# Contracting over the rows in use, turning BK in halves, and pairing chunk and state products in an attention, convolution and RWKV-7 kernel

**Profiler page.** How to read it: one execution, slowest core, us unless ns; L and a number is a source line. 1 busy time by engine, 2 the same in 40 slices (tenths; PEclk the granted TensorE clock), 3 DMA queues, 4 the chain that set the end, 5 groups by cost and what they waited for, 6 DMA issues and landing times.

```text
span 1671.4 us, 31408 instructions
## 1 busy us (share of the span) xinstructions
PE 1585.9 (95%) x12656; PEld 1413.0 (85%) x12656; DVE 799.7 (48%) x1368; ACT 621.5 (37%) x1135; POOL 530.1 (32%) x235
## 2 busy tenths in 40 slices
PE   7999998989999999999999999999999989999896
PEld 6878877989999999999989888888889867777764
DVE  4443453564314141285444643232415799556655
ACT  5556555353323231242223533232314443433321
POOL 3222220224444444214432244444441244450020
PEclk9999998999999999999999999999999999999998
DMA  5111110223222322223222223232322122200001
GB/s 192 52 51 41 56 56 15 77 76 99 92 89 93 98 89 89 76 69 106 90 88 65 81 96 100 89 100 89 101 88 77 63 89 87 87 19 3 3 26 50
DMA packets 35401, 125.66 MB, mean 75 GB/s; under 512 B 3920, under 2 KB 4048, under 8 KB 35280
## 3 DMA queue, kind: packets, MB, share of 16 engines
q1 hardware_dynamic: 35280, 123.90, 23.0%
HBM read 121.79 MB, written 2.10 MB: 74 GB/s over the span
## 4 chain that ended last, share of the span: by engine, by line
PE 83%; DVE 11%; issue 3%; ACT 2%; DMA 1%; POOL 0%; DVEq 0%; ACTq 0%; SPq 0%
PE G L1418 66%; PE G L1692 3%; PE ST L1692 3%; PE PV L1562 2%; PE ST L1391 2%; PE PV L1692 1%; PE G L1534 1%; PE PO L1692 1%; DVE rstd L866 1%; DMA raw<-weights_dram 1%; PE PO L1547 1%; DVE acc L1322 1%; DVE wlo L905 1%; PE ST L1534 1%; DVE t L1172 0%
## 5 line engine op out<-in xcount | busy, mean ns | idle before, releaser
L462 POOL TENSOR_TENSOR wlo<-raw,whi 128x1024 fp32r<-128x1024 f32 x209 | 506.8, 2426 | 1098.8 <-ACT whi L511 658.7
L1418 PE MATMUL G<-xh,whi 128*128 128x258 f32 (+3 forms) x1504 | 374.1, 311 | 14.0 <-DVE t L1011 6.9
L1418 PE MATMUL G<-xl,whi 128*128 128x258 f32 (+3 forms) x1504 | 360.1, 302 | 0.0
L1418 PE MATMUL G<-xh,wlo 128*128 128x258 f32 (+3 forms) x1504 | 358.0, 301 | 0.0
L1418 PE MATMUL G<-ah,whi 128*128 128x256 f32 (+2 forms) x1024 | 279.2, 314 | 4.7 <-DVE al L1147 2.9
L1418 PEld LDWEIGHTS G<-xh,whi 128*128 128x128 f32 x1504 | 245.7, 191 | 38.2 <-issue 19.4
L1418 PE MATMUL G<-ah,wlo 128*128 128x256 f32 (+2 forms) x1024 | 277.3, 312 | 0.0
L1418 PE MATMUL G<-al,whi 128*128 128x256 f32 (+2 forms) x1024 | 277.2, 311 | 0.0
L521 ACT ACTIVATE whi<-raw 128x1024 fp32r<-128x1024 f32 x112 | 118.8, 1060 | 419.0 <-PE G L1418 414.6
L1418 PEld LDWEIGHTS G<-xl,whi 128*128 128x128 f32 x1504 | 245.5, 190 | 10.7
L1418 PEld LDWEIGHTS G<-xh,wlo 128*128 128x128 f32 x1504 | 246.3, 190 | 9.7
(11 more groups left out here) (310 smaller groups left out, 2044.9 us busy)
## 6 DMA issues: line engine op xcount, KB each, us to landing
raw<-weights_dram SPq DMA_DIRECT2D x225, 512.0 KB, 3.6
hres<-xT_dram SPq DMA_DIRECT2D x8, 264.0 KB, 6.8
out_dram<-hres SPq DMA_DIRECT2D x8, 256.0 KB, 2.1
con<-consts_dram SPq DMA_DIRECT2D x1, 512.0 KB, 8.3
mat<-mats_dram SPq DMA_DIRECT2D x1, 512.0 KB, 9.1
con<-consts_dram SPq DMA_DIRECT2D x1, 392.0 KB, 6.3
vec<-vecs_dram SPq DMA_DIRECT2D x1, 203.0 KB, 2.6
```

Of the source, the lines that this page charges most:

```text
L462: nc.gpsimd.tensor_tensor(wlo[:, s], raw[:, s % 2], whi[:, s].bitcast(F32), ALU.subtract)\
L1418: last_of[0] = nc.tensor.matmul(to[:, p0:p1], wt[:, w, ws], xt[:, k, t0 - off:t1_ - off], start=k == 0 and q == 0, stop=k == KT - 1 and q ...
```

**Starting point.**

| | before |
|---|---|
| time, median of 3 | 1670.08 us (1669.62 to 1673.21) |
| profiled execution, its own time | 1673.21 us |
| its span | 1671.4 us |
| mean granted TensorE clock | 0.984 |
| TensorE busy | 1585.9 us (95%) |
| VectorE, ScalarE, GpSimd busy | 799.7, 621.5, 530.1 us |
| TensorE busy, 50 to 289 us (attention) | 225.68 of 239 us |
| TensorE busy, 1460 to 1671 us (recurrence and output projection) | 178.78 of 211 us |

**Reference program.**

```python
# attention: blocks of queries, the first of 16 (meta) rows, four of 128; keys 0..qe
for qs, qe in _query_blocks(L):
    s = jnp.einsum('bqhcd,bkhcd->bhcqk', q[:, qs:qe], k[:, :qe]).astype(jnp.float32) * scale
    ...
    a = (p[:, :, 0] - lam * p[:, :, 1]).astype(v.dtype)
    outs.append(jnp.einsum('bhqk,bkhe->bqhe', a, v[:, :qe]))
o = _rmsnorm(jnp.concatenate(outs, axis=1), subln_g) * (1.0 - lam_init)

# RWKV-7, 8 heads of 64, state 64 x 64 for each head
def step(state, inp):
    r_t, k_t, v_t, w_t, kk_t, a_t = inp
    sa = jnp.einsum('bhvk,bhk->bhv', state, -kk_t)
    state = (state * w_t[:, :, None, :]
             + sa[..., None] * (kk_t * a_t)[:, :, None, :]
             + v_t[..., None] * k_t[:, :, None, :])
    y_t = jnp.einsum('bhvk,bhk->bhv', state, r_t)
    return state, y_t
```

**Modification.** In attention the zero padding goes: no memsets, and the products of the meta block contract over their 16 rows in place of 128 (`keys` gives 16 for the first block of keys). In the recurrence the turning of BK is done in two steps, one head of the pair each, the first ahead of D4 and the second behind `td`, and the positions in JOIN follow the longer list. `from_state` and `from_chunk` become one function, `outputs`: the output of chunk c - 1 is computed, chunk product first, behind `u` of chunk c.

```diff
--- before.py
+++ after.py
@@ -326,6 +326,9 @@
         def queries(i):
             return (0, META) if i == 0 else (META + P * (i - 1), P)
 
+        def keys(i):
+            return [(0, META)] + [(META + P * j, P) for j in range(i)]
+
         def span(i):
             return META + P * i
 
@@ -371,8 +374,9 @@
 
 
         START = [("gram", 0), ("gram", 1), ("lm", 0), ("lm", 1)]
-        SYSTEM = [("rv", 0), ("D2", 0), ("D2", 1), ("D4", 0), ("y2", 0), ("D4", 1), ("y2", 1), ("at", 0), ("D8", 0),
-                  ("y3", 0), ("D8", 1), ("y3", 1), ("bk", 0), ("y4", 0), ("y4", 1), ("w", 0), ("td", 0), ("td", 1)]
+        SYSTEM = [("rv", 0), ("D2", 0), ("D2", 1), ("bk", 0), ("D4", 0), ("y2", 0), ("D4", 1),
+                  ("y2", 1), ("at", 0), ("D8", 0), ("y3", 0), ("D8", 1), ("y3", 1), ("y4", 0), ("y4", 1), ("w", 0),
+                  ("td", 0), ("td", 1), ("bk", 1)]
         SYSTEM += [(n, g) for n in ("ht", "z1", "z2", "z3") for g in range(2)] + [("q", 0), ("pt", 0)]
 
         UNDER = {("z2", 1): START[:1], ("z3", 1): START[1:2], ("pt", 0): START[2:]}
@@ -380,7 +384,7 @@
         CHAIN = [("u", 0)] + [(n, c + d) for c in range(NCH - 1) for n, d in (("s", 0), ("u", 1))]
         TAIL = CHAIN + [("y", 0), ("mu", 0), ("sq", 0), ("var", 0), ("sd", 0)] + [("norm", i) for i in range(7)]
 
-        JOIN = {"u": 4, "s": 4, "mix": 19, "y": 18}
+        JOIN = {"u": 5, "s": 5, "mix": 20, "y": 19}
 
         def woven():
 
@@ -626,7 +630,7 @@
                         post_squares(b0 + DOWN[c - 1], i, cols, *pre)
 
 
-            act.wait_ge(oss_set, 7)
+            act.wait_ge(oss_set, 3)
             nc.scalar.activation(warm[:], eps_t[:, 0:1], ACT.Square)
             act.wait_ge(vec_loaded, 16)
             split(0, 0)
@@ -800,8 +804,7 @@
                 elif name == "D2":
                     copy_out("d2_ready", n2, "d2_out", PB2[:, g].rearrange("p k c t -> p (k c t)"), bank(2 + g))
                 elif name == "bk":
-                    for x in range(2):
-                        copy_out("bk_turned", p + 1, "bk_out", BKt[p % 2][x][:], chunks(bank(x)))
+                    copy_out("bk_turned", n2, "bk_out", BKt[p % 2][g][:], chunks(bank(g)))
                 elif name == "w":
                     copy_out("w_ready", p + 1, "w_out", Wm, chunks(bank(0)))
                 elif name == "D4":
@@ -1025,11 +1028,6 @@
             nc.vector.memset(eps_t[:, 0:1], EPS).then_inc(oss_set, 1)
             nc.vector.memset(eps_t[:, 1:2], GN_EPS).then_inc(oss_set, 1)
             nc.vector.memset(oss[:], 1.0).then_inc(oss_set, 1)
-            nc.vector.memset(aT[:, :, 0, :], 0.0).then_inc(oss_set, 1)
-            nc.vector.memset(vtok[:, :, 0, :], 0.0).then_inc(oss_set, 1)
-            nc.vector.memset(o_sc[:, :, 0, :], 0.0).then_inc(oss_set, 1)
-            nc.vector.memset(prob[:, 0, 1, 0:META], 0.0).then_inc(oss_set, 1)
-            dve.wait_ge(oss_set, 7)
             dve.wait_ge(vec_loaded, 16)
             lam = vec[:, V_LAM:V_LAM + 256].rearrange("p (a b n) -> p a b n", a=2, b=2)
             for a in range(2):
@@ -1546,11 +1544,7 @@
                 for j in range(1, i + 1):
                     nc.tensor.transpose(PO[:, P * (j - 1):P * j], pr[:, META + P * (j - 1):META + P * j], ident)
                 mb, m0 = meta_bank(i)
-                if i:
-                    last = nc.tensor.transpose(mb[0:META, m0:m0 + rows], pr[:, 0:META], ident)
-                else:
-                    last = nc.tensor.matmul(mb[0:META, m0:m0 + rows], pr[:, 0:META], ident[:, 0:rows], start=True, stop=True)
-                last.then_inc(at_ready, 1)
+                nc.tensor.transpose(mb[0:META, m0:m0 + rows], pr[0:rows, 0:META], ident[0:rows, 0:rows]).then_inc(at_ready, 1)
 
             def values(t):
                 h, i = divmod(t, 5)
@@ -1558,8 +1552,8 @@
                 pe.wait_ge(at_copied, t + 1)
                 if t >= 1:
                     pe.wait_ge(o_copied, t)
-                for j in range(i + 1):
-                    last = nc.tensor.matmul(PV[0:rows, 0:P], aT[:, t % 2, j, 0:rows], vtok[:, h % 2, j, :],
+                for j, (_, nk) in enumerate(keys(i)):
+                    last = nc.tensor.matmul(PV[0:rows, 0:P], aT[0:nk, t % 2, j, 0:rows], vtok[0:nk, h % 2, j, :],
                                             start=j == 0, stop=j == i)
                 last.then_inc(o_ready, 1)
 
@@ -1578,10 +1572,7 @@
                 for i in range(5):
                     q0, rows = queries(i)
                     p0 = q0 + BANK - SPLIT
-                    if i:
-                        last = nc.tensor.transpose(ST[:, p0:p0 + rows], o_sc[:, h % 2, i, :], ident)
-                    else:
-                        nc.tensor.matmul(ST[:, p0:p0 + rows], o_sc[:, h % 2, i, :], ident[:, 0:rows], start=True, stop=True)
+                    last = nc.tensor.transpose(ST[:, p0:p0 + rows], o_sc[0:rows, h % 2, i, :], ident[0:rows, 0:rows])
                 last.then_inc(ot_ready, 1)
 
             def quarter(s, i):
@@ -1788,12 +1779,13 @@
                         .then_inc(S("d2_ready"), 1)
                 elif name == "bk":
 
-                    pe.wait_ge(S("vt_out"), 2 * (p + 1))
-                    pe.wait_ge(S("at_out"), p + 1)
+                    if g == 0:
+                        pe.wait_ge(S("vt_out"), 2 * (p + 1))
+                    else:
+                        pe.wait_ge(S("at_out"), p + 1)
                     for c in range(NCH):
-                        for x in range(2):
-                            last = nc.tensor.transpose(bank(x)[:, CH * c:CH * c + CH],
-                                                       BK[ROW[x], p, c].rearrange("p k t -> p (k t)"), eye(x, c))
+                        last = nc.tensor.transpose(bank(g)[:, CH * c:CH * c + CH],
+                                                   BK[ROW[g], p, c].rearrange("p k t -> p (k t)"), eye(g, c))
                     last.then_inc(S("bk_turned"), 1)
                 elif name == "w":
                     pe.wait_ge(S("bk_out"), 2 * p + 1)
@@ -1842,15 +1834,13 @@
                         last = both(at8(5), of(at_), of(Ya), h)
                     last.then_inc(S("pt_ready"), 1)
 
-            def from_state(p, c):
+            def outputs(p, c):
 
                 for x in range(2):
-                    mm(at8(7)(x, c), state(p, c)[ROW[x]], rcv(p, x, c), stop=False)
-
-            def from_chunk(p, c):
-
-                for x in range(2):
-                    last = mm(at8(7)(x, c), UV[p % 2][x][:, c, :], MR[p % 2][x][:, c, :], start=c == 0)
+                    last = mm(at8(7)(x, c), UV[p % 2][x][:, c, :], MR[p % 2][x][:, c, :], stop=c == 0)
+                if c >= 1:
+                    for x in range(2):
+                        last = mm(at8(7)(x, c), state(p, c)[ROW[x]], rcv(p, x, c), start=False)
                 return last
 
             def tail(p, name, c):
@@ -1863,7 +1853,12 @@
                     for x in range(2):
                         last = mm(bank(6)[ROW[x], 0:CH], BK[ROW[x], p, c, 1, :], state(p, c)[ROW[x]])
                     last.then_inc(S("u_ready"), 1)
-                    from_state(p, c)
+                    if c == 1:
+                        if p == 0:
+                            pe.wait_ge(S("ya_ready"), 4)
+                        else:
+                            pe.wait_ge(S("sd_ready"), p)
+                    outputs(p, c - 1)
                 elif name == "s":
                     if p == 0 and c == 0:
                         pe.wait_ge(S("ya_ready"), 3)
@@ -1871,15 +1866,9 @@
                     for x in range(2):
                         last = mm(bank(6)[ROW[x], CH:2 * CH], BKt[p % 2][x][:, c, :], U[x][:, c, :])
                     last.then_inc(S("s_ready"), 1)
-                    if c == 0:
-                        if p == 0:
-                            pe.wait_ge(S("ya_ready"), 4)
-                        else:
-                            pe.wait_ge(S("sd_ready"), p)
-                    from_chunk(p, c)
                 elif name == "y":
                     pe.wait_ge(S("u_out"), 2 * NCH * (p + 1))
-                    from_chunk(p, NCH - 1).then_inc(S("y_ready"), 1)
+                    outputs(p, NCH - 1).then_inc(S("y_ready"), 1)
                 elif name == "mu":
                     pe.wait_ge(S("yt_out"), p + 1)
                     mm(bank(7), blk, gn_y).then_inc(S("mu_ready"), 1)
```

**Outcome.** Slower: a run takes 1.6% more time than it did.

The changed kernel took 1696.56 us (median of 4 runs, 1694.27 to 1703.68) and the kernel before 1670.35 us: a ratio of 1.0156, 95% interval 1.0133 to 1.018, so 26 us slower. The forecast was 1682.5 us, 1675 to 1692, and the measured time lies above that range. The direction was right, and the forecast loss of 12 us was half of what came.

The account below looks back on a forecast made before the run. The prediction took TensorE to bound both changed stages; 5.6 us for the recurrence's alternation, 0.8 us and perhaps as much again for BK, and 6 us for attention summed to 12.4 us slower, 1682.5 us, range 1675 to 1692 us.

Parts of the forecast that it names:

- alternation of shapes is what costs: TensorE in attention and the recurrence: fewer contraction rows remove hardly any work, while added switches between array shapes cost time.
- the memsets of the padding: Zero-padding memsets in attention: they lie under the load of the first weights, so dropping them is worth nothing.
- the price of a trip: TensorE's change to another array shape and back, read from rows of the earlier profile: 0.2 us each.
- The forecast's 5.6 us for this part: Recurrence, u, chunk, state and s alternating: one trip more in each of 7 rounds of 4 pairs, 28 x 0.2 us.
- rival: Whole kernel: changed rows cost nothing, earlier BK turn and fuller u-to-s gap swallow 2 us: 1668 us; faster by over 0.2%: 5%.
- attention: 32 value products and 8 head turns gain 16-row members: 40 trips, 8 us, 6 counted since waits for ScalarE's copies absorb some.
- the BK turn: Recurrence, BK turned in two halves: a trip per pair, 0.8 us, perhaps as much again for transposes on one row half.

**Why the prediction was right in direction and half in size.**

**The main cause.** The value products of the meta keys, cut from 128 padded rows to their 16 rows, are the largest part of what made the kernel slow, 16 to 19 of the 26 us. With the attention part of the change alone the kernel took 1689.5 us against 1670.5 us (ratio 1.0095); with only these products put back on 128 rows it took 1669.3 us (ratio 0.9989). They cost in two ways. Directly, each of 32 groups of value products grew by 0.27 to 0.39 us with its way in, and attention ended 9.5 us later in the trace (369.8 against 360.3 us). Indirectly, kernels with these products run at a lower granted TensorE clock: on average 0.979 in the changed kernel and 0.978 with the attention part alone, against 0.985 before and 0.985 with the products put back. At 1.2 to 1.4 us for 0.001 that is 7 to 9 us.

**Step that held: alternation of shapes is what costs.** The forecast said that fewer rows save nothing, since the columns stay, and that each trip to another shape and back costs time. When the 16-row product was issued twice in a row, the second added 0.22 us, the price of a 128-row product, while the first costs 0.27 to 0.39 us more than that; and with 64 rows in place of 16 the groups took 0.97 and 1.19 us, as with 16. The Trainium skill names such a cost in "TensorEngine Tiling (Array Packing)", Tiling Modes: "Changing tiling mode (not just tile) drains the TensorE". The traces agree in that a trip costs time, 0.27 to 0.39 us; the drain itself they do not show. That the memsets of the padding are worth nothing held too: the first product starts at 10.9 us with them and at 11.0 us without.

**Step that failed: the price of a trip.** The forecast took 0.2 us. In attention a trip costs 0.27 to 0.39 us. In the chunk chain a round went from 1.76 to 2.04 us, 0.28 us more. The forecast had misread its rows there: it took the 0.63 us of a system step ahead of the 128-row product s, against 0.51 us elsewhere, for the price of the way in. In the old round s started 0.05 us after VectorE had written U, so a part of that was a wait for U; in the changed kernel, where U is written 0.39 us early, the same step takes 0.56 us. What the forecast did not see is that products without their neighbour cost more: s alone holds TensorE for 0.27 us, where s and the chunk product took 0.38 us together, and u alone 0.26 us, where u and the state product took 0.24 us together. By these rows a trip is worth about 0.35 us, an estimate, of which the vanished wait pays 0.07 us. With the pairing of chunk and state products alone the kernel took 1676.2 us (ratio 1.0035, interval 1.0014 to 1.0056), 5.7 us more at an equal clock. The forecast's 5.6 us for this part is thus met by luck: the trips cost more than it said, and they swallowed waits that it had counted in its rival alone.

**Step that failed: attention.** The forecast set 40 trips at 8 us and took 2 off for waits for ScalarE's copies that would absorb some. The count held, the price and the named wait did not. The 32 trips of the value products cost 10.7 us (1.34 us a head), and the 8 head turns 0.27 us each, 2.2 us: 13 us. TensorE's waits between 20 and 357 us sank from 17.5 to 13.4 us in all, but those for ScalarE's aT rose from 3.5 to 4.0 us; what sank were waits for VectorE's al (5.5 to 3.1) and kT (2.6 to 0.9). So 4 us were absorbed, the head turns' share nearly whole: with narrow turns and wide value products the kernel took 1669.3 us. That leaves 9 us, and attention ended 9.5 us later, against the 6 us of the forecast.

**Step that was missing: the clock.** The forecast had no term for it, and it is the largest miss, 7 to 9 of the 14 us. From 240 to 320 us the granted clock was 0.91 in the kernel before, 0.80 with the attention part alone and 0.96 with the value products back at 128 rows. The clock has two levels, 2.4 and 1.2 GHz, and lower means are a mix of stretches at both. That the value products bring the lower clock is shown by putting them back; why they do is open. Whether it is the change of shape or the small number of rows is not shown either, for with 64 rows the clock was 0.977 to 0.985.

**Step that fell short: the BK turn.** The forecast charged a trip per pair, 0.8 us in all, and perhaps as much again for transposes on one half. In the trace eight transposes on one half take the 0.64 us that sixteen on alternating halves took, and the period of a pair grew by 0.80 us, so up to 3.2 us. The time with this change alone was 1670.4 us, ratio 1.000 with an interval of 0.19% to either side, at a mean clock of 0.987 against 0.985; at an equal clock it costs 1.9 us (+-0.8), an estimate from the executions of all kernels. The Trainium skill, "TensorE: Matmul & The Clock Gate", Part 3 on packing small matmuls, says that a weight load overlaps products in flight only where the row group differs. The trace fits this for the transposes, with 0.04 us for each on alternating halves and 0.08 us on one, but no run shows that the weight load is what decides. For full products it does not hold here: the 128-row weight loads of the projections take 0.19 us each and follow one another every 0.12 us, so by their records they overlap products on the same rows.

**The rival did not come.** The other side named was that rows cost nothing and waits of 2 us vanish, at 1668 us. The waits of s for U did vanish in the changed kernel, from 2.2 us to none in the view of waits, since more work lies between u and s; but the trips cost more than they gave. With the same outputs moved behind s, which saves the trip, the waits came back as 2.1 us and the kernel took 1695.6 us, 3.8 us less than the changed kernel at an equal clock. The old order, the state product behind u and the chunk product behind s, keeps equal shapes side by side and has one product more between u and s; by these figures it is the fastest of the three orders, though it too waits for U.

**The sum.** The parts alone give ratios of 1.0095, 1.0035 and 1.000, 1.3% together, and the whole 1.56% (1.33% to 1.8%). They add up within their intervals. At an equal clock the whole costs 18.0 us and the parts 7.8, 5.7 and 1.9 us; the other 8 us are the clock's, and 2.5 us (+-1.5) appear only with all parts together and are not explained by any run.

**What to carry to other kernels.**

Don't trim a contraction to the rows in use where its neighbours use all 128: the padded rows of zeros cost no time on TensorE here, and a lone narrow product cost a trip of 0.27 to 0.39 us. Where narrow products are needed, put them side by side, let those on different row halves alternate, and keep enough between a product and the one that needs its copied result. Before a step's length is read as the price of a shape, look whether the next step starts just after another engine has written its input: here 0.07 us of wait stood in no view. In a kernel that TensorE bounds, compare times at an equal granted clock; here this brought out a cost of 1.9 us that the raw times hid.

**What the runs showed of the hardware.**

- Contracting over 16 or 64 rows among products of 128 costs the same: 0.96 and 1.18 us against 0.97 and 1.19 us for the same groups, which took 0.67 and 0.97 us with 128 rows; over the kernel 7.8 and 7.4 us at an equal clock.
- A 128-column float32 product over 16 rows behind another of its shape costs 0.22 us, as over 128 rows.
- Thirty-two trips from 128 to 16 rows and back in attention went with a granted clock lower by 0.006 to 0.008 over the execution, worth nearly as much as the longer products themselves.
- In the chunk chain one more trip between 64 and 128 rows made a round longer by 0.28 us, about 0.35 us without the wait that it swallowed.
- Eight transposes on one row half took 0.64 us, and sixteen on alternating halves 0.64 us too.
